# Router logits of a two-layer decoder step with the expert weights stationary in four column groups

### What is the reference?

```python
def moe_swiglu(h, router_w, router_b, w1, w3, w2):      # h (B, T, 1024), router_w (1024, 8), float32
    logits = (h @ router_w + router_b).astype(jnp.float32)
    top_v, top_i = lax.top_k(logits, TOP_K)             # TOP_K = 2
    gates = jax.nn.softmax(top_v, axis=-1)
    combine = jnp.sum(jax.nn.one_hot(top_i, N_EXPERTS, dtype=jnp.float32) * gates[..., None], axis=-2)
    y = jnp.zeros_like(h)
    for e in range(N_EXPERTS):
        y = y + combine[..., e:e + 1].astype(h.dtype) * swiglu(h, w1[e], w3[e], w2[e])
    return y
```

### Which lines change?

The router weights go into the spare columns 0 to 8 of a buffer whose blocks are 32 columns wide (the rest are zeros, and column 8, which an earlier stage leaves behind, isn't read later). Each of the eight matmuls now holds a 128x32 block of router weights and moves the 264 tokens; block k goes to column group k % 4, so four partial sums land on partition groups of 32. ScalarE copies them to SBUF, and three matmuls with a folding matrix add the four groups and turn the result token-major. The bias comes by DMA to all partitions and is added on VectorE in the copy out of PSUM. The first group of transposes stands between the logits and the fold, the next three between the fold and the ranks, and the last two behind the ranks.

```diff
-        rwt = keep(NB, NE)
+        rwt = csil                       # (NB, 32)
+        lgt = scr[:, NB - 1, :]
...
-                    sp.dma_start(rwt[:, :, :], io["rw"]).then_inc(S("router_in"), 16)
-                    sp.dma_start(rbr[0:1, :], io["rb"]).then_inc(S("router_in"), 16)
+                    sp.dma_start(rwt[:, :, 0:NE], io["rw"]).then_inc(S("router_in"), 16)
+                    sp.dma_start(rbr, io["rb"].to_broadcast([128, NE])).then_inc(S("router_in"), 16)
...
+            for k in range(NB):
+                ready(k)
+                g = 32 * (k % 4)
+                ins = pe.matmul(bank[0][g:g + 32, 0:T], rwt[:, k, :], h[:, k, 1:T + 1], start=(k < 4), stop=(k >= 4))
+            ins.then_inc(S("logits_t"), 1)
+
+            def token_major(q):
+
+                t, g = q // 2, q % 2
+                a, b_ = TOK[t]
+                wait(pe, "tok_ev", q - 1)
+                for j in range(4):
+                    ins = pe.transpose(bank[2 + q % 2][0:b_ - a, 128 * j:128 * j + 128],
+                                       h[:, 4 * g + j, 1 + a:1 + b_], ident)
+                ins.then_inc(S("tokmajor"), 1)
+
+            token_major(0)
+            pe.wait_ge(S("logits_sb"), 1)
             for t, (a, b_) in enumerate(TOK):
-                o = bank[0][0:b_ - a, 16 * t:16 * t + NE]
-                for k in range(NB):
-                    if t == 0:
-                        ready(k)
-                    pe.matmul(o, h[:, k, 1 + a:1 + b_], rwt[:, k, :], start=(k == 0), stop=False)
-                ins = pe.matmul(o, ones[0:1, 0:b_ - a], rbr[0:1, :], start=False, stop=True)
+                ins = pe.matmul(bank[1][0:b_ - a, 16 * t:16 * t + NE], lgt[:, a:b_], fold[:, 0:NE], start=True, stop=True)
             ins.then_inc(S("logits"), 1)
-            for t, (a, b_) in enumerate(TOK):
-                for g in range(2):
...
+            for q in range(1, 4):
+                token_major(q)
             pe.wait_ge(S("ranks_in"), 1)
...
             ins.then_inc(S("ranked"), 1)
+            for q in range(4, 6):
+                token_major(q)
             pe.wait_ge(S("tok_ev"), 6)
...
             act.wait_ge(S("conv_o"), 32)
+            act.wait_ge(S("logits_t"), 1)
+            A(lgt, bank[0][:, 0:T], ACT.Copy).then_inc(S("logits_sb"), 1)
...
-            b0 = bank[0][:, 0:48].rearrange("p (t e) -> p t e", t=3)
-            link(dve.tensor_copy(lg[0:T // 3, :, :], b0[0:T // 3, :, 0:NE]))
+            b1 = bank[1][:, 0:48].rearrange("p (t e) -> p t e", t=3)
+            dve.wait_ge(S("router_in"), 32)
+            link(TT(lg[0:T // 3, :, :], b1[0:T // 3, :, 0:NE], mid(rbr[0:T // 3, :], 3), ALU.add))
```

More of the change, by code:

```diff
@@ L217, in build @@
             e_Btm e_Ktm e_Vtm e_W e_W2 e_X e_SA e_Y e_S0 s_in s_out s_terms s_read s_fold heads_ready
-            gn_square gn_sum gn_root gn_rstd gn_mid gn_out ff_up ff_h x_new glu_gate glu_mm conv_done tap
+            gn_square gn_sum gn_root gn_rstd gn_mid gn_out ff_up ff_h x_new logits_t logits_sb glu_gate glu_mm conv_done tap
             tap_g tapped_g diag conv_mm conv_ev ln_mean ln_centered ln_square ln_root ln_scaled z_ready logits
@@ L670, in _ @@
             pwait_taken(pe, ("pw2", NB - 2))
-            for t, (a, b_) in enumerate(TOK):
-                o = bank[0][0:b_ - a, 16 * t:16 * t + NE]
-                for k in range(NB):
-                    if t == 0:
-                        ready(k)
-                    pe.matmul(o, h[:, k, 1 + a:1 + b_], rwt[:, k, :], start=(k == 0), stop=False)
-                ins = pe.matmul(o, ones[0:1, 0:b_ - a], rbr[0:1, :], start=False, stop=True)
-            ins.then_inc(S("logits"), 1)
-            for t, (a, b_) in enumerate(TOK):
-                for g in range(2):
[L681 to L686, removed]
+            for k in range(NB):
[13 more added lines that the diff above has]
+            pe.wait_ge(S("logits_sb"), 1)
+            for t, (a, b_) in enumerate(TOK):
+                ins = pe.matmul(bank[1][0:b_ - a, 16 * t:16 * t + NE], lgt[:, a:b_], fold[:, 0:NE], start=True, stop=True)
+            ins.then_inc(S("logits"), 1)
+            for q in range(1, 4):
+                token_major(q)
             pe.wait_ge(S("ranks_in"), 1)
```

### Where does the old version spend its time?

One profiled execution on the slowest core, in us unless ns is written; L12 is line 12 of the kernel. 1 busy time (PEld: TensorE's weight loads), 2 busy tenths in 40 slices (PEclk: granted clock), 3 DMA queues, 4 the chain that ended last, 5 costly groups with the idle time before them and its releaser, 6 DMA issues.

```text
span 1360.4 us, 37137 instructions
## 1 busy us (share of the span) xinstructions
PE 1252.6 (92%) x17260; PEld 990.5 (73%) x17260; DVE 399.0 (29%) x960; ACT 224.6 (17%) x495; POOL 146.1 (11%) x197
## 2 busy tenths in 40 slices
PE   5999989999989899999976878899999999999995
PEld 2487767676658788888865766787787887878884
DVE  1718642322233200000037994421120210202203
ACT  2432122232220200000010003310010110110102
POOL 2000054234300000000039210000000000000000
PEclk8789989999998999999988999789999999999998
DMA  9423347637691843334252291548778788797801
GB/s 385 200 93 124 124 179 274 272 137 279 236 380 45 232 141 133 106 107 147 75 234 93 96 77 47 232 177 336 279 305 326 295 336 299 302 347 281 312 3 34
DMA packets 51727, 274.76 MB, mean 202 GB/s; under 512 B 21874, under 2 KB 22898, under 8 KB 26482
## 3 DMA queue, kind: packets, MB, share of 16 engines
q1 hardware_dynamic: 40754, 266.74, 52.7%
q10 hardware_dynamic: 9536, 1.41, 2.9%
q0 software_dynamic: 1280, 4.20, 0.8%
HBM read 267.74 MB, written 4.58 MB: 200 GB/s over the span
## 4 chain that ended last, share of the span: by engine, by line
PE 83%; DVE 9%; DMA 5%; issue 1%; ACT 1%; DVEq 0%; SPq 0%; ACTq 0%
PE bank L761 18%; PE bank L474 11%; PE bank L719 9%; PE bank L567 7%; PE bank L620 7%; PE bank L623 7%; DVE arena L1246 6%; PE bank L634 6%; DMA arena<-in_ada 5%; PE bank L708 3%; PE bank L440 3%; PE bank L452 2%; PE bank L746 2%; PE bank L585 1%; PE bank L565 1%
## 5 line engine op out<-in xcount | busy, mean ns | idle before, releaser
L761 PEld LDWEIGHTS bank<-arena 128*64 128x64 f32 x5632 | 238.0, 137 | 36.9 <-issue 34.8
L761 PE MATMUL bank<-arena 128*64 128x96 f32 x5632 | 254.3, 248 | 5.6 <-issue 5.0
L474 PE MATMUL bank<-arena 128*128 128x264 f32 x640 | 150.1, 397 | 3.6 <-ACT arena L947 3.6
L474 PEld LDWEIGHTS bank<-arena 128*128 128x128 f32 x640 | 124.1, 195 | 30.1 <-issue 4.7
L620 PE MATMUL bank<-arena 128*128 128x264 f32 x480 | 117.6, 399 | 22.6 <-DVE arena L1256 15.0
L719 PE MATMUL bank<-arena 128*32 128x256 f32 x2112 | 131.1, 382 | 0.3 <-issue 0.3
L620 PEld LDWEIGHTS bank<-arena 128*128 128x128 f32 x480 | 94.0, 197 | 42.5 <-DVE arena L1256 16.3
L1370 DVE TENSOR_TENSOR arena<-bank,arena 128x96 f32<-128x96 f32 x88 | 22.7, 258 | 320.5 <-ACT arena L974 320.5
L567 PEld LDWEIGHTS bank<-arena 64*64 64x64 f32 x3200 | 102.3, 139 | 19.2 <-issue 13.7
L567 PE MATMUL bank<-arena 64*64 64x64 f32 x3200 | 107.7, 224 | 8.3 <-DVE arena L1167 4.6
L623 PE MATMUL bank<-arena 128*128 128x264 f32 x480 | 111.9, 385 | 0.0
(11 more groups left out here) (230 smaller groups left out, 1063.7 us busy)
## 6 DMA issues: line engine op xcount, KB each, us to landing
arena<-in_moe SPq DMA_DIRECT2D x88, 1536.0 KB, 8.6
arena<-in_ada SPq DMA_DIRECT2D x56, 1024.0 KB, 8.5
arena<-in_up SPq DMA_DIRECT2D x22, 1024.0 KB, 5.1
arena<-in_rkv SPq DMA_DIRECT2D x12, 1024.0 KB, 4.9
arena<-in_pw SPq DMA_DIRECT2D x12, 1024.0 KB, 6.9
arena<-in_down SPq DMA_DIRECT2D x16, 704.0 KB, 4.1
arena<-in_wo SPq DMA_DIRECT2D x4, 1024.0 KB, 7.6
arena<-in_state POOLq DMA_DIRECT2D x8, 256.0 KB, 5.5
```

The costliest lines, as they stand in the source:

```text
L474: ins = pe.matmul(b[:, 0:T], w[:, n % 2, k, :], rhs(k), start=(k == 0), stop=(k == NB - 1))
L761: ins = pe.matmul(bank[f % 2][c:c + 64, CAP * o:CAP * o + CAP], w[:, o, k, c:c + 64], h[:, k, 0:CAP], start=(k == 0), stop=(k == NB - 1))
```

### What were the times without the change?

| what | value |
|---|---|
| time, median of 3 | 1361.03 us (1354.76 to 1361.45) |
| profiled execution, its own time | 1362.15 us |
| its span | 1360.4 us |
| PE busy | 1252.6 us (92%) |
| DVE busy / ACT busy | 399.0 us (29%) / 224.6 us (17%) |
| chain that ended last | PE 83%, DVE 9%, DMA 5% |
| L474, 640 full-width matmuls of 264 columns | 150.1 us busy |
| L684, 24 transposes | 4.9 us busy |
| PE idle before L761, L719 (the experts) | 5.6 us, 0.3 us |

### Faster or slower?

The kernel now needs 0.55% less time.

The changed kernel takes 1353.3 us (median of 17 runs, 1346.84 to 1355.54) against 1361.03 us (the median of 17 runs as well as of the first three); the ratio is 0.9945 with a 95% interval of 0.9929 to 0.9961, which is 7.5 us (5.3 to 9.7) of 1361. The profiled execution took 1355.3 us, with a span of 1353.5 us.

The account below looks back on a forecast made before the run. TensorE and VectorE in turn were taken to bound the stretch from norm to first expert. A gather 5.6 us earlier, plus a possible full-clock gather, capped little above 8.5 us, was put at 7 us: 1354 us, range 1349 to 1358.5.

Parts of the forecast that it names:

- Time saved between norm and first expert is saved at the end: Norm to first expert hangs on TensorE and VectorE in turn; experts keep TensorE busy, so savings there reach the end.
- The logits end 4.7 us earlier: Router logits: 54 short matmuls become eight following ScalarE's additions; logits at about 869.1 us instead of 873.8, gaining 4.7 us.
- A third of the transposes moves behind the ranks and covers VectorE's selection: Ahead of the gather: the moved transposes cover VectorE's first selection, before which TensorE was idle for 1.80 us.
- The rank matmuls, at half clock, take about 1 us longer: Rank matmuls ahead of the gather: then at half clock, taking about 1 us off the gain.
- The gather starts 5.6 us earlier: Gather ahead of the first expert: starts near 876.5 us instead of 882.1, which is 5.6 us.
- A fuller TensorE may run the gather at full clock; the job list caps what that gives: Gather, 7.95 us at half clock, may speed up; VectorE's job list, ending near 889, caps gain little above 8.5 us.
- The way to the other side, a clock lost behind a wait for the job list: First expert: TensorE waits for VectorE's job list, runs the first blocks at half clock, losing all the gain: 1363 us.

### Why was the prediction right?

The forecast was 1354 us with 1349 to 1358.5 us as the range; 1353.3 us were measured. The main cause of the outcome is the logits' new form: eight matmuls with 264 moving columns in four column groups, which keep up with ScalarE, so that VectorE reads the logits 5.52 us after ScalarE's first addition instead of 10.24 us. With the old order of the transposes put back, the kernel keeps the gain (ratio 0.9945 in both); with the new order alone the ratio is 1.0001 (0.9971 to 1.0031). Two conditions go with the form: with all eight matmuls in one column group VectorE read the logits after 8.72 us, and where they were held until all of h was ready the full clock stayed away and 3.67 of the 6.12 us gained at the gather were lost.

That the sum came so near is in part luck. It reached 7 us as 5.6 us at the gather and more for a gather at full clock; the gather was 6.1 us earlier, its full clock never came, and in the pair of profiles 6.5 us had been gained at the first down matmul and another 1.0 us by the end. That last part is less than the 5.4 us by which the rest of the kernel differed among the eight profiled executions, so no cause is shown for it. The forecast gave 0.50 to a gain of over 0.5% and 0.46 to less; 0.55% was measured, and its interval (0.39% to 0.71%) holds both.

The steps of the prediction, one by one:

- **Time saved between norm and first expert is saved at the end.** Right as far as the scatter lets it be seen. The first down matmul comes 6.5 us earlier, and the measured gain is 7.5 us with an interval of 5.3 to 9.7 us. TensorE is idle ahead of the experts' matmuls for 3.8 us in all, against 5.9 us before.
- **The logits end 4.7 us earlier.** Right, 4.72 us, but on a wrong count. The forecast took the 54 records of the old logits for 54 matmuls (they are 27) and a wide matmul at half clock for 0.5 us. Alone in one column group such a matmul takes 0.84 us (eight in 6.69 us), and in that form the kernel took 1356.22 us. The sum held because the four groups work side by side, and by luck because the clock came back: from the last addition to VectorE's reading the forecast had 1.95 us at half clock, and 1.96 us were measured with the full clock from 867.6 us on. At half clock the way from the end of the logit matmuls to that reading alone took 0.58 us longer (1.85 us against 1.27). Held until all their inputs were there, the eight took 1.99 us at half clock, 0.25 us each. That is 3.4 times as fast as one group (whose last 0.7 us ran at full clock); the Trainium skill, page "TensorEngine Tiling (Array Packing)", section "Overview", gives up to four times for 32 columns, and these two runs agree with it nearly.
- **A third of the transposes moves behind the ranks and covers VectorE's selection.** It fills that time, and it is worth nothing here: with the old order the ranks start 7.61 us after the first logit matmul instead of 7.57, and the gather 0.4 us earlier, since the last copies no longer stand ahead of it. With the old logits the same move makes the gather 1.36 us earlier. The likely reason, argued from the rows and not tested by itself: with the new logits all six groups, now at full clock and one of them ahead of the fold, are done just when VectorE's choice is there, so nothing is left in front of the ranks to move away.
- **The rank matmuls, at half clock, take about 1 us longer.** Wrong; this term failed. From their start to VectorE's reading they took 1.88 us against 1.81 us, since the clock was at 1.00 from 867.6 to 874.5 us; in the kernel before it was at 1.00 there as well. Where the full clock was kept away, by holding the logits until all of h was ready, they took 3.31 us, and the gather came 3.67 us later, of which 2.2 us are the clock's alone. So the early clock is a condition of the gain that the sum didn't have. The old logits, entered at full clock, fell to half within 3 us and gained nothing (ratio 1.002, 0.9987 to 1.0053), and the same new form, started 2.9 us later, stayed at half: so the early clock came with the new form and its early start together, and neither the form nor a full clock at the start was enough by itself.
- **The gather starts 5.6 us earlier.** 6.1 us. It starts 12.37 us after the first addition instead of 18.49. The step lacked the clock (a gain) and the last copy of the turned tiles, which holds the gather for about half a microsecond longer than the selection does.
- **A fuller TensorE may run the gather at full clock; the job list caps what that gives.** Neither happened. The clock fell at 874.5 us, behind 1.13 us of idle time and the small rank matmuls, the gather took 7.95 us as before, and half clock lasted until 888.1 us. The job list did wait 2.18 us for the exponential, as forecast. Its last operation began at 888.15 us (about 889 were forecast), and VectorE's first product at 889.83 us waited for ScalarE and not for the list.
- **The way to the other side, a clock lost behind a wait for the job list,** didn't come up, for TensorE never waited for it. The first expert did begin at half clock, for 2.9 us (885.16 to 888.1 us), but so it had before, for 3.8 us (890.61 to 894.4 us).

The Trainium skill, page "TensorE: Matmul & The Clock Gate", section "Part 1: The HAM clock gate (the "warmup" mystery)", says that the throttled clock is the default state and that activity releases it. The traces have both levels: the changed kernel's logits began at 0.50 and left 1.00 behind them, and the clock fell within TensorE's wait of 3.75 us ahead of the logits and again 1.9 us behind its wait of 1.13 us ahead of the ranks. But no forecast of the moment could be had from that sentence: in the kernel before, TensorE was busy for 2.00 of 2.00 us from 870 to 872 us and still at 0.50, and with the logits held until all of h was ready the clock stayed at 0.50 from 865 to 892 us, though TensorE was busy for 23.5 us of the last 25.

What stays open: how far the old logits would come at a full clock that lasts (the rank matmuls, also 8 columns wide, took 1.70 us for 18 records, 0.09 us each, at full clock, where the old logits' records took 0.16 at half, so an estimate is that some of the 4.7 us would be had that way); whether one column group would do at a full clock that lasts; and what would keep the clock up through the gather. None of these was tried.

### What carries over to other kernels?

When the moving operand of a matmul has 8 columns and the stationary one 88, the time goes into weight loads (busy for 1.95 of 2.00 us in the old logits, 0.72 of 2.00 in the new form in one group). Turn it round, and spread the blocks over column groups, for at half clock the kernel without the groups lost 3.2 of the 4.7 us gained at the logits and 3.0 of the 6.1 us gained at the gather. Price a move of work out of the path against the kernel in which the rest of the change is already made: beside the old logits it was worth 1.4 us, beside the new ones nothing. And a time "at full clock" is a condition of a sum: ask what the engine did ahead of it, since a start 2.9 us later of the same eight matmuls cost this stage 3.7 us, of which 2.2 us are the clock's.

### What did the runs show of the hardware?

- The same place of the kernel had either clock, by what stood there: the new logits began at 0.50, and 2.6 us later the clock was 1.00 (in one column group 6.0 us later); the old logits took 9.3 us at 0.50 throughout, and when they were entered at 1.00 the clock was 0.50 within 3 us, with TensorE busy for 1.77 of 2.00 us in the stretch in which it fell.
- Seven added matmuls on constant data in a wait of 3.75 us moved neither end of the stage: 0.64 us of the wait was left, and the gather came at 18.49 us (before) and 12.27 us (changed kernel, 12.37 without them).
- A start later by 2.9 us (first logit matmul 3.71 instead of 0.78 us after the first addition) was followed by 25 us at 0.50, through the logits, ranks and gather and into the first expert.
